# Attention values with V as the stationary operand, and probabilities scaled before they are turned

### Which function is being tuned?

```python
s = jnp.einsum("bqhd,bqkhd->bhqk", qb, kg).astype(jnp.float32) * scale
s = jnp.where(valid[:, None], s, -jnp.inf)
p = jax.nn.softmax(s, axis=-1).astype(v.dtype)
return jnp.einsum("bhqk,bqkhd->bqhd", p, vg)
...
o_attn = dsa_attention(q, k, v, iq, ik, iw, n_keep) @ w_attn_o[l]
...
o_ssm = y @ w_ssm_o[l]
mixed = (jax.nn.sigmoid(ga) * o_attn + jax.nn.sigmoid(gm) * o_ssm) @ w_out[l]
```

### What was edited?

V becomes the stationary operand and the turned probabilities move. The two heads of a pair write to the two halves of the array's columns, so that their outputs stand one above the other in feature layout, tokens along the free axis. The division by the row sums moves ahead of the turn: VectorE scales each head's probabilities in place, after the exponential and before TensorE turns them (with a true transpose, as before). The turns of the output, the tile `o_mix` they read and their waits go away; the high and low halves of the output are taken straight from the output banks, three of the four inside the loop. The second block's attention keeps the old form; its output halves only get names and places of their own.

```diff
VectorE:
+                def divided(h):
+                    dve.wait_ge(exp_done, l * HEADS + h + 1)
+                    V.reciprocal(row_inv[:, h, :], row_sum[:, h, :])
+                    dve.drain()
+                    for a, e, tt in ((0, P, 0), (P, CW, 1)):
+                        p = probs[:, h % 2, a:e]
+                        ins = V.tensor_scalar(p, p, row_inv[:, h, tt:tt + 1], None, ALU.mult)
+                    ins.then_inc(probs_ready, 1)
...
                     if p:
                         turn_evac(2 * p - 1)
+                    if l < DEPTH:
+                        divided(2 * p)
+                        divided(2 * p + 1)
                     between(p)
                     if p % 2 and p > 1:
-                        normalise(p // 2 - 1)
+                        if l < DEPTH:
+                            o_low(l, p // 2 - 1)
+                        else:
+                            normalise(p // 2 - 1)
                 turn_evac(HEADS - 1)
-                normalise(3)
                 if l < DEPTH:
-                    for r in range(3):
-                        o_low(l, T_OT, r)
                     between(HEADS // 2)
-                    o_low(l, T_OT, 3)
+                    o_low(l, 3)
+                else:
+                    normalise(3)
ScalarE:
                     turn_evac(l, 2 * p, t0)
+                    if l < DEPTH and p % 2 and p > 1:
+                        o_high(l, p // 2 - 1)
                 if l < DEPTH:
-                    o_high(l, T_OT, 0)
-                    o_high(l, T_OT, 1)
                     ahead(l, [(U_SO + 3, 3)])
-                    o_high(l, T_OT, 2)
-                    ahead(l, crossed(U_AO)[0:1])
-                    o_high(l, T_OT, 3)
+                    o_high(l, 3)
TensorE:
+                def pair_values(p):
+                    for h in (2 * p, 2 * p + 1):
+                        arrived(T, l, t0 + h)
+                    i = o0 + p // 2
+                    if p % 2 == 0:
+                        take(O, l, i)
+                    o = O.bank[O.use(l, i)[0]]
+                    c = (p % 2) * SEQ
+                    rows = ((slice(0, HD), 2 * p), (slice(HD, P), 2 * p + 1))
+                    for r, h in rows:
+                        M(o[r, c:c + SEQ], qkv[:, 2, 0, h * HD:(h + 1) * HD], probsT[:, h % 2, 0:SEQ], start=True, stop=False)
+                    for r, h in rows:
+                        ins = M(o[r, c + P:c + SEQ], qkv[:, 2, 1, h * HD:(h + 1) * HD], probsT[:, h % 2, SEQ:CW], start=False, stop=True)
+                    if p % 2:
+                        ins.then_inc(o_full, 1)
...
-                    if p:
+                    if p and l < DEPTH:
+                        pair_values(p - 1)
+                    elif p:
                         values(2 * p - 2)
                         values(2 * p - 1)
                     for h in (2 * p, 2 * p + 1):
-                        pe.wait_ge(exp_done, l * HEADS + h + 1)
+                        if l < DEPTH:
+                            pe.wait_ge(probs_ready, l * HEADS + h + 1)
+                        else:
+                            pe.wait_ge(exp_done, l * HEADS + h + 1)
                         turn(l, t0 + h, [(c, P, probs[:, h % 2, c:c + P], P) for c in (0, P, 2 * P)])
-                values(HEADS - 2)
-                values(HEADS - 1)
                 if l < DEPTH:
-                    o_turn(l, 0)
-                    o_turn(l, 1)
                     so_part(15)
-                    o_turn(l, 2)
+                    pair_values(7)
+                else:
+                    values(HEADS - 2)
+                    values(HEADS - 1)
...
-                for r, p in ((1, 0), (3, 1)):
-                    for i in (r - 1, r):
-                        arrived(T, l, T_OT + i)
+                for p in range(2):
+                    arrived(O, l, O_AT + 2 * p)
+                    arrived(O, l, O_AT + 2 * p + 1)
                     part(l, U_AO, p, feature_chunk, OTH, OTL)
-                    if p == 0:
-                        o_turn(l, 3)
                     part(l, U_AO + 1, p, feature_chunk, OTH, OTL)
```

More of the change, by code:

```diff
@@ L204, in build @@
             [("pad_a", [P, 24 * SEQ], f32), ("qT", [P, 8, SEQ], f32), ("kT", [P, 8, SEQ], f32)],
-            [("gates", [P, 2, KT, SEQ], f32), ("pad_b", [P, 8 * SEQ], f32), ("oT_hi", [P, KT, SEQ], f32r),
-             ("oT_lo", [P, KT, SEQ], f32r), ("y_first", [P, 2, 4, SEQ], f32r), ("y_third", [P, 2, 4, SEQ], f32r), ("x_dt", [P, TT, 1024], f32)],
+            [("gates", [P, 2, KT, SEQ], f32), ("pad_b", [P, 8 * SEQ], f32), ("o2T_hi", [P, KT, SEQ], f32r),
+             ("o2T_lo", [P, KT, SEQ], f32r), ("y_first", [P, 2, 4, SEQ], f32r), ("y_third", [P, 2, 4, SEQ], f32r), ("x_dt", [P, TT, 1024], f32)],
             [("f_hi", [P, FT, SEQ], f32r), ("f_lo", [P, FT, SEQ], f32r)],
@@ L211, in build @@
             [("pad_ada", [P, KT * SEQ], f32), ("ada_first", [P, ADA_FIRST, D], f32)],
-            [("pad_o", [P, 56 * SEQ], f32), ("o_tok", [P, TT, D], f32)],
+            [("pad_o", [P, 64 * SEQ], f32), ("oT_hi", [P, KT, SEQ], f32r), ("oT_lo", [P, KT, SEQ], f32r)],
             [("pad_s", [P, 72 * SEQ], f32), ("sq", [P, KT, SEQ], f32)])
         (qkv, iq, iqT, ik, ikT, idx_relu, idx_score, idx_left, xs, bc, zg) = region[0]
-        (_, qT, kT), (gates, _, OTH, OTL, Y0, Y1, xdt), (FH, FL), (F2H, F2L) = region[1:5]
-        (_, alibi_sb, fox_bias, rows2_sb, g2), (_, ada_first), (_, o_mix), (_, sq) = region[5:]
+        (_, qT, kT), (gates, _, O2H, O2L, Y0, Y1, xdt), (FH, FL), (F2H, F2L) = region[1:5]
+        (_, alibi_sb, fox_bias, rows2_sb, g2), (_, ada_first), (_, OTH, OTL), (_, sq) = region[5:]
         ident = cst[:, slice(*CST["ident"])]
@@ L232, in build @@
         S = Banks(bank, sem, "score", 60)
-        T = Banks(bank, sem, "turn", 45)
+        T = Banks(bank, sem, "turn", 41)
         O = Banks(bank, sem, "outp", 22)
@@ L238, in build @@
         mod_flat = mod[:].rearrange("p l c -> p (l c)")
-        T_IQ, T_A, T_CS, T_AT, T_OT = 0, 3, 4, 25, 41
+        T_IQ, T_A, T_CS, T_AT = 0, 3, 4, 25
         T_X, T_SUM, T_Q, T_K = (5, 11), (9, 10, 22, 24), 15, (19, 20, 21, 23)
@@ L267, in build @@
         max_ready, exp_done, o_ready, o_full = sem("max_ready"), sem("exp_done"), sem("o_ready"), sem("o_full")
+        probs_ready = sem("probs_ready")
         oT_hi_ready, oT_ready = sem("oT_hi_ready"), sem("oT_ready")
@@ L554, in square_y, with o_high, turned_high @@
                 A(work[:, f % 4, SEQ:2 * SEQ], zg[:, f, :], ACT.Square).then_inc(y_sq, 1)
-            def o_high(l, t0, r):
+            def o_high(l, r):
+                b, k = O.use(l, O_AT + r)
+                act.wait_ge(o_full, 6 * l + 2 + r)
+                A(OTH[:, 2 * r:2 * r + 2, :], O.bank[b][:], ACT.Copy).then_inc(oT_hi_ready, 1)
+            def turned_high(l, t0, r):
                 b, k = T.use(l, t0 + r)
                 act.wait_ge(T.full[b], k + 1)
-                A(OTH[:, 2 * r:2 * r + 2, :], T.bank[b][:], ACT.Copy).then_inc(oT_hi_ready, 1)
+                A(O2H[:, 2 * r:2 * r + 2, :], T.bank[b][:], ACT.Copy).then_inc(oT_hi_ready, 1)
             act.wait_ge(c_full, 16)
@@ L681, in mix_high @@
                     A(HH[:, 2 * j:2 * j + 2, :], gates[:, 0, 2 * j:2 * j + 2, :], ACT.Copy, scale=0.5).then_inc(mix_hi, 1)
-                ahead(l, crossed(U_AO)[1:4] + [(U_AO + 2, 0)])
+                ahead(l, crossed(U_AO) + [(U_AO + 2, 0)])
                 mix_high(0)
@@ L751, in _ @@
             for r in range(4):
-                o_high(l, T2_OT, r)
+                turned_high(l, T2_OT, r)
             residual_units(l, V_OUT)
@@ L962, in normalise @@
                     ins.then_inc(O.read[b], 1)
-                    if l < DEPTH:
-                        dve.drain().then_inc(o_ready, 1)
-                o_tok = o_mix if l < DEPTH else qkv[:, 0]
+                o_tok = qkv[:, 0]
+                def divided(h):
[6 more added lines that the diff above has]
+                    ins.then_inc(probs_ready, 1)
                 def head_max(h):
@@ L988, in attention, with o_low, turned_low @@
                         turn_evac(2 * p - 1)
+                    if l < DEPTH:
+                        divided(2 * p)
+                        divided(2 * p + 1)
                     between(p)
                     if p % 2 and p > 1:
-                        normalise(p // 2 - 1)
+                        if l < DEPTH:
+                            o_low(l, p // 2 - 1)
+                        else:
+                            normalise(p // 2 - 1)
                 turn_evac(HEADS - 1)
-                normalise(3)
                 if l < DEPTH:
-                    for r in range(3):
-                        o_low(l, T_OT, r)
                     between(HEADS // 2)
-                    o_low(l, T_OT, 3)
-            def o_low(l, t0, r):
+                    o_low(l, 3)
+                else:
+                    normalise(3)
+            def o_low(l, r):
```

(36 more changed lines are left out.)

### What did one profiled run look like?

The page is one execution under the profiler, slowest core; times in us unless marked ns, Lnnn a source line. Parts: engine busy times, 40 slices in busy tenths (PEclk is TensorE's granted clock), DMA queues, the critical chain, the costliest instruction groups (busy, mean ns, idle before and its releaser), DMA issues.

```text
span 1737.2 us, 34020 instructions
## 1 busy us (share of the span) xinstructions
PE 1646.3 (95%) x13306; PEld 1588.3 (91%) x13306; DVE 897.6 (52%) x1762; ACT 861.1 (50%) x1416; POOL 1266.6 (73%) x948
## 2 busy tenths in 40 slices
PE   8999999999999999989999999999999977699999
PEld 7989998998999999989998999999999975599999
DVE  6677675477546642676675477544422184422200
ACT  2554555555456653554545545456654433245532
POOL 2677965666869998777965666969987890059996
PEclk8999999999999999999999999999999986599999
DMA  8445744456446675546754457546655750036664
GB/s 305 148 155 187 251 149 144 158 182 245 159 163 230 213 247 186 154 146 205 238 154 141 152 181 251 155 140 184 190 179 165 244 165 2 1 98 195 192 185 133
DMA packets 85518, 302.76 MB, mean 174 GB/s; under 512 B 9840, under 2 KB 12528, under 8 KB 85104
## 3 DMA queue, kind: packets, MB, share of 16 engines
q1 hardware_dynamic: 85360, 300.59, 53.2%
HBM read 299.50 MB, written 1.05 MB: 173 GB/s over the span
## 4 chain that ended last, share of the span: by engine, by line
PE 69%; DVE 12%; POOL 5%; issue 5%; ACT 4%; DVEq 3%; DMA 1%; SPq 0%; ACTq 0%; POOLq 0%
PE gemm_bank L1536 57%; POOL w_lo L409 5%; PE turn_bank L1703 2%; ACT w_hi L427 2%; DVE ada_acc L780 2%; PE turn_bank L1670 1%; DVE conv L780 1%; DVE h_lo L1288 1%; DVEq L1247 1%; DVE probs L979 1%; PE outp_bank L1663 1%; PE outp_bank L1860 1%; DVE idx_score L780 1%; PE outp_bank L1738 1%; PE outp_bank L1740 1%
## 5 line engine op out<-in xcount | busy, mean ns | idle before, releaser
L409 POOL TENSOR_TENSOR w_lo<-w_raw,w_hi 128x512 fp32r<-128x512 f32 x944 | 1266.4, 1373 | 459.4 <-ACT w_hi L427 439.9
L427 ACT ACTIVATE w_hi<-w_raw 128x1024 fp32r<-128x1024 f32 x472 | 492.1, 1046 | 639.9 <-PE gemm_bank L1536 564.0
L1536 PE MATMUL gemm_bank<-h_hi,w_hi 128*128 128x256 f32 x2112 | 602.2, 285 | 11.6 <-DVE conv L780 9.1
L1536 PE MATMUL gemm_bank<-h_lo,w_hi 128*128 128x256 f32 x2112 | 593.2, 281 | 0.0
L1536 PE MATMUL gemm_bank<-h_hi,w_lo 128*128 128x256 f32 x2112 | 592.1, 280 | 0.0
L1536 PEld LDWEIGHTS gemm_bank<-h_hi,w_hi 128*128 128x128 f32 x2112 | 400.4, 190 | 20.8 <-DVE conv L780 11.0
L1536 PEld LDWEIGHTS gemm_bank<-h_lo,w_hi 128*128 128x128 f32 x2112 | 400.6, 190 | 0.2
L1536 PEld LDWEIGHTS gemm_bank<-h_hi,w_lo 128*128 128x128 f32 x2112 | 400.3, 190 | 0.0
L780 DVE SCALAR_TENSOR_TENSOR conv<-gemm_bank,params_sb,conv 128x255 f32<-128x255 f32 (+1 forms) x320 | 139.5, 478 | 165.8 <-ACT conv L714 110.6
L1536 PE MATMUL gemm_bank<-w_hi,h_hi 128*128 128x256 f32 (+2 forms) x704 | 205.1, 291 | 2.2 <-DVE h_lo L780 1.3
L1536 PE MATMUL gemm_bank<-w_lo,h_hi 128*128 128x256 f32 (+2 forms) x704 | 200.2, 284 | 0.0
(11 more groups left out here) (296 smaller groups left out, 2232.4 us busy)
## 6 DMA issues: line engine op xcount, KB each, us to landing
w_raw<-in_stream SPq DMA_DIRECT2D x458, 512.0 KB, 3.6
ada_w<-in_w_ada SPq DMA_DIRECT2D x80, 512.0 KB, 4.5
ada_first<-in_w_ada SPq DMA_DIRECT2D x16, 512.0 KB, 12.0
w_raw<-in_stream SPq DMA_DIRECT2D x8, 256.0 KB, 3.0
alibi_sb<-in_alibi SPq DMA_DIRECT2D x1, 1920.0 KB, 8.5
rows_sb<-in_rows SPq DMA_DIRECT2D x1, 1536.0 KB, 11.8
residual<-in_x_t SPq DMA_DIRECT2D x1, 1024.0 KB, 6.7
out_x<-residual SPq DMA_DIRECT2D x4, 256.0 KB, 4.0
```

Of the source, the lines that this page charges most:

```text
L409: ins = nc.gpsimd.tensor_tensor(w_lo[:, s, e], w_raw[:, s, e], w_hi[:, s, e].bitcast(f32), ALU.subtract)
L427: A(w_hi[:, s, 0:n], w_raw[:, s, 0:n], ACT.Copy).then_inc(hi_ready, 1)
L1536: ins = M(o, a, b, start=first and i == 0, stop=last and i == len(passes) - 1, skip_group_check=True)
```

### How fast was the old version?

| what | value |
|---|---|
| median time of 3 runs (lowest to highest) | 1733.81 us (1727.04 to 1736.06) |
| the profiled execution's own time | 1739.18 us |
| its span | 1737.2 us |
| PE busy | 1646.3 us (95%) |
| PEld busy | 1588.3 us (91%) |
| DVE busy | 897.6 us (52%) |
| ACT busy | 861.1 us (50%) |
| POOL busy | 1266.6 us (73%) |
| mean DMA traffic | 174 GB/s |

### What was expected?

TensorE and VectorE together were taken to bound the attention loop. Per layer 1.6 + 3.5 + 0.9 - 2.8 = 3.2 us, somewhat more in the second, gave about +7 us: 1741 us, range 1727 to 1756.

### What happened to the run time?

The kernel now needs 2.9% more time.

The kernel after took 1783.62 us (median of 4 runs, 1780.25 to 1785.84), the kernel before 1732.18 us beside it: ratio 1.0291, 95% interval 1.0268 to 1.0315. It is slower by about 51 us. The profiled executions differ by 44.8 us in span (1782.0 against 1737.2), since the profiled one of the kernel before, at 1739.18 us, lay 7 us above its median.

The account below looks back on a forecast made before the run.

Parts of the forecast that it names:

- In pairs one and two slack hides it; in pairs three to six some 3.5 us show: Attention loop: VectorE's net added 1.1 to 1.6 us per pair, ahead of the turns, shows only as 3.5 us per layer.
- TensorE's gain: Attention loop: a pair's values take about 0.8 us instead of 1.55, and the output turns go, 1.8 us per layer.
- the other outcome named: TensorE bounds the whole attention loop: 7 us per layer come off, 1720 us; faster by over 0.5% was given 0.13.
- Scaling: VectorE in the attention loop: 384 columns near 0.55 us; with reciprocal and drain about 0.8 us a head, 1.6 a pair.
- The first pair (pair 0): First pair of the loop: scaling delays the low halves of y, which stand on the chain, by 1.6 us per layer.
- The end of the stage: End of the attention loop: shorter values, missing output turns and the wait for normalising save about 2.8 us per layer.
- the later last turn: End of the attention loop: the last turn comes 0.9 us later per layer.

### Why was the prediction wrong?

The kernel took 1783.6 us where 1741 us was forecast, with a range up to 1756; the direction was right, the size wrong by far (51 us slower instead of 7), and most of the loss came by a mechanism that the forecast did not hold.

The main cause of the measured loss is a ring of in-order waits that the change closed. VectorE waits for a pair's exponentials before it scales them, and the rows of the modulation product stand behind that wait in its order. The rows free the buffers of loads that stand in the DMA queue ahead of weight chunks, and ScalarE needs those chunks before its next exponentials. One turn took 14.6 us where a pair of heads had taken about 8.8. With the modulation loads put two chunks later in the queue (from the second pair on), and nothing else changed, the kernel took 1748.0 us instead of 1783.6. The same move took only 4.4 us off the kernel before (1732.3 us), so with the loads later in both kernels the change costs 15.6 us instead of 51. Pairs 1 to 3 of the eight pairs 0 to 7 went from 41.75 to 26.41 us in the first layer, against 26.33 us before the change. The wait alone is enough to close the ring: with the scaling left out and only VectorE's wait for the exponentials kept, the kernel took 1759.7 us, and with both left out 1735.8 us, against 1734.3 us for the kernel before.

The step that failed: "In pairs one and two slack hides it; in pairs three to six some 3.5 us show". The prediction priced the scaling as VectorE time and set it against VectorE's idle time. In pair 1 slack did hide it (8.32 us against 8.59 before). But pairs 2 and 3 took 12.51 and 20.92 us where they had taken 8.63 and 9.11, and pairs 1 to 3 together cost 15.4 us in the first layer and 16.6 in the second. The price was not only the 0.7 us of one head's scaling but what stood behind its wait, a link that the forecast put at nothing. The rows had started without waiting for the exponentials of their own pair; now VectorE stood up to 7.1 us ahead of them, and the DMA queue with it. The trace of before held a warning that was not followed up: ScalarE already waited 17.3 us there for weight chunks, and the chain went from a row through the queue and a load of 6.37 us to ScalarE (chain of the kernel before: start us, us, engine, tile and line):

```profile
392.05 2.15 DVE ada_acc L780
...
394.21 0.33 SPq L346
...
394.58 6.37 DMA w_raw<-in_stream
...
400.98 0.06 ACT w_hi L427
```

Only the link from a pair's exponentials to the same pair's rows was missing; before the change the rows stood behind the turns of the pair ahead.

The Trainium skill's page "PSUM — Partial Sum Buffer", section "Engine vs sequencer instructions", says that ScalarE's, VectorE's and GpSimd's queues are strict FIFO. The trace agrees: VectorE stood 7.13 us for the exponentials of pair 3, and once the scaling was done its rows ran with no wait of their own for a load, so they had been held by order alone.

Point by point, by what the runs showed:

- TensorE's gain was sized well: a pair's values took 0.80 us, where "about 0.8" was forecast against 1.55. But it did not show in the time. Without scaling and without its wait the kernel took 1735.8 us, ratio 1.0003, so the other outcome named, 1720 us with TensorE as the bound, is not there either. In that run's trace VectorE waited 3.9 us in pair 3 for ScalarE's high half of the output, which the change had moved into the loop.
- Scaling was forecast at 0.8 us a head and took 0.70 (reciprocal to reciprocal, 429.10 to 429.80). Pairs 4 to 6 became 2.1 us longer in the first layer and 4.7 in the second, with the loads later 3.1 and 4.7, where 3.5 was forecast for pairs 3 to 6.
- The first pair (pair 0) was forecast at +1.6 us and cost 4.7 in the first layer, 3.1 in the second. The delay itself was right, but TensorE stood idle for 2.59 us until the low halves of y came and then ran its next 24 matmuls in 5.49 us, where the kernel before needed 3.07 us in the first layer and 4.62 in the second. In the first layer, with the scaling left out and only its wait kept, the pair took 15.9 us instead of 18.5; 13.8 before.
- The end of the stage, from the last pair's start to the first matmul of the attention projection, was forecast at a gain of 2.8 us less 0.9 us for the later last turn, 1.9 us net. It gained 0.37 us in the first layer and 1.3 in the second.

With the modulation loads later, 11 us of loss remain against the kernel before (ratio 1.0066), and 15.6 us against that kernel with the same move. The forecast's own terms gave 7 us: the mechanisms it named are there but were sized too small, the first pair and the end of the stage above all, and the one that mattered was lacking.

What stays open: whether the missing gain of TensorE's shorter work is all explained by VectorE's wait in pair 3 for the high half of the output, 3.0 us a layer or more. That wasn't tried alone.

### What carries over to other kernels?

Before a wait is put into an engine's program, read what stands behind it in that engine's order, and follow each piece to what it releases: a buffer, a place in a DMA queue, another engine's next step. If that leads back to the thing waited for, the price is a turn of the whole ring besides the added instructions, and idle time of the engine is no measure of it. A DMA queue that mixes loads for two consumers ties them together; placing the slower consumer's loads later unties them, as long as that consumer can wait: with the first pair's two loads moved as well, this kernel took 1760.3 us instead of 1748.0.

### What did the hardware show that was not expected?

The same scaling of 384 columns took 0.55 us in most heads and 1.39 us where GpSimd was in the midst of a subtraction. Of the 32 heads of both layers 23 took 0.55 us; nine took 0.68 to 1.60 us, and during each of these a subtraction was already running or began midway. VectorE and GpSimd timelines of the kernel after:

```profile
401.03 1.39 DVE L977 TENSOR_SCALAR probs<-probs,row_inv 128x128 f32<-128x128 f32 x2
...
402.58 0.55 DVE L977 TENSOR_SCALAR probs<-probs,row_inv 128x128 f32<-128x128 f32 x2
```

```profile
399.58 2.50 POOL L410 TENSOR_TENSOR w_lo<-w_raw,w_hi 128x512 fp32r<-128x512 f32 x2 [0.56 <-ACT w_hi L428]
```

The slow one ends at 402.42, just after GpSimd does (402.08). The Trainium skill's page "SBUF — State Buffer", section "Who interferes with whom", states that `tensor_scalar` can take the port pair that VectorE shares with GpSimd, and that whichever comes second is blocked until the first is done. These two rows agree with it.

TensorE's clock showed in the first pair. The timeline of the kernel after:

```profile
378.65 0.58 PE L1560 MATMUL gemm_bank<-h_hi,w_hi 128*128 128x256 f32 x1 [2.59 <-DVE h_lo L1312]
379.04 0.41 PE L1560 MATMUL gemm_bank<-h_lo,w_hi 128*128 128x256 f32 x1
379.25 0.41 PE L1560 MATMUL gemm_bank<-h_hi,w_lo 128*128 128x256 f32 x1
```

After 2.59 us of idleness the matmuls follow each other every 0.21 us, and the granted clock from 379 to 383 us was 0.50, the lower of the two levels (1.2 instead of 2.4 GHz). In the kernel before they came every 0.12 us in the same chunk, after 0.59 us of idleness, at a granted clock of 1.00 from 372 to 387 us. But the idle time alone does not decide it, as the chain of the kernel before shows for this chunk in its two layers:

```profile
375.03 3.07 PE gemm_bank L1536 x24
```

```profile
1024.70 4.62 PE gemm_bank L1536 x24
```

In the second layer the idle time ahead was 0.58 us, the same work stood before it, and yet the granted clock fell to 0.50 (from 1025.7 to 1027.7 us). Without scaling and wait it was the other way round, 4.44 us in the first layer and 3.07 in the second, both after 0.58 us. So the 2.4 us that this chunk lost in the first layer are the clock's, but that the longer wait brought the clock down is not shown: it fell after 0.6 us of idleness as well.
